# Two-layer hybrid decoder: last mixer projection regrouped by token tile, router weights loaded first, final norm ahead of the overflow branches

## The edit

- Last projection, both layers: unit 0 is taken with both tiles, units 1 to 3 with tile 0, then units 1 and 2 with tile 1, the transposes of tile 0, and unit 3 with tile 1. Tile 0's norm comes before tile 1 is added; the first splits of the next stage move behind parts of the norms.
- Router: its weights are loaded at the start, into a buffer of their own; tile 0's 16 products follow the last projection, tile 1's the transposes of tile 1, each into its own bank.
- End: every pass adds, norms and stores its result itself, in quarters of 512 columns, and the branches (now nested) come after.

```diff
@@ -101,7 +101,8 @@
         psum = ctx.enter_context(nc.psum_tensor("psum", [P, 8, 512], F32))
...
@@ -326,6 +326,9 @@
             return q % 4, q // 4
         gate_end, up_end = (4, 12, 24, 34), (8, 16, 28, 36)
+        finished = y_back[:, :, 0, :]
+        squares = y_back[:, :, 1, :]
         flat = psum[:, :, :].rearrange("p b c -> p (b c)")
         GATE, UP, DOWN, TURN = 0, 1024, 2048, 3072
...
@@ -429,15 +432,27 @@
             def expert_stream(half):
                 each_expert(sp, half, expert_units)
-            expert_stream(0)
-            sp.wait_ge(most_ready, 1)
-            for half in range(1, PASSES):
+            def store_out(half):
+                if half:
+                    sp.wait_ge(stored, 64 * half)
+                for t in range(TT):
+                    for a in range(2):
+                        sp.wait_ge(out_ready, 4 * half + 2 * t + a + 1)
+                        sp.dma_start(out[0, t * P:(t + 1) * P, 512 * a:512 * a + 512], finished[:, t, 512 * a:512 * a + 512]).then_inc(stored, 16)
+            def rest(half):
                 with sp.If(sp.value_load(most_i[0:1, 0:1], min_val=0, max_val=T) > CAPACITY * half):
                     expert_stream(half)
-            for t in range(TT):
-                sp.wait_ge(out_ready, 2 * t + 2)
-                sp.dma_start(out[0, t * P:(t + 1) * P, :], hn[:, t, :]).then_inc(stored, 16)
-            sp.wait_ge(stored, 16 * TT)
+                    store_out(half)
+                    if half + 1 < PASSES:
+                        rest(half + 1)
+                    sp.wait_ge(stored, 64 * (half + 1))
+            expert_stream(0)
+            store_out(0)
+            sp.wait_ge(most_ready, 1)
+            rest(1)
+            sp.wait_ge(stored, 64)
         @block.gpsimd
...
@@ -479,6 +494,7 @@
             pool.dma_start(rope_sb[:, :, :, :], rope.rearrange("(t p) (a b) -> p t a b", p=P, a=3)).then_inc(rope_landed, 16)
             pool.dma_start(pos_b, cmp_pos.rearrange("l v (c a) d -> (l v c) (a d)", a=2)).then_inc(posb_landed, 16)
             pool.dma_start(sb_b, sgu_b.rearrange("l g t -> (l g) t")).then_inc(posb_landed, 16)
+            pool.dma_start(rw[:, :, :], router_w[0].rearrange("(k p) e -> p k e", p=P)).then_inc(rw_landed, 16)
             for L in range(LAYERS):
@@ -537,7 +553,6 @@
                     pool.wait_ge(x_cleared, 16 * EXPERTS)
             pool.wait_ge(h_mixed, 4)
-            pool.dma_start(rw[:, :, :], router_w[0].rearrange("(k p) e -> p k e", p=P)).then_inc(rw_landed, 16)
             load_gain(4, final_norm_g)
             nc.gpsimd.iota(slot_no[:, :], pattern=[[1, P]], base=0, channel_multiplier=0,
                            allow_small_or_imprecise_dtypes=True).then_inc(consts, 1)
...
-                    act.wait_ge(written[t], counts[t])
-                    nc.scalar.activation(hn[:, t, :], h[:, t, :], ACT.Square, accum_out=ssq[:, t:t + 1]).then_inc(act_sum, 1)
-                    sums[0] += 1
-                    act.wait_ge(act_sum, sums[0])
-                    root(t)
+                    norm_root(t, written[t], counts[t])
+            def norm_root(t, written, count):
+                act.wait_ge(written, count)
+                nc.scalar.activation(hn[:, t, :], h[:, t, :], ACT.Square, accum_out=ssq[:, t:t + 1]).then_inc(act_sum, 1)
+                sums[0] += 1
+                act.wait_ge(act_sum, sums[0])
+                root(t)
             sums = [0]
-            def transposed(n, bank, dst, ready):
-                for b in range(4):
+            def transposed(n, bank, dst, ready, quarters=range(4)):
+                for b in quarters:
                     act.wait_ge(hnT_done, 4 * n + b + 1)
                     k = 4 * (b % 2)
                     nc.scalar.activation(dst[:, k:k + 4, b // 2 * P:(b // 2 + 1) * P],
...
@@ -763,11 +786,19 @@
                     act.wait_ge(merged, 4 * L + b + 1)
                     nc.scalar.activation(xT_hi[:, 2 * b:2 * b + 2, :].rearrange("p a t -> p (a t)"),
                                          gates[:, 2 * b:2 * b + 2, :].rearrange("p a t -> p (a t)"), ACT.Copy).then_inc(mg_hi, 1)
-                split_to(min(base + MIX_UNITS + 1, MOE_U - 1))
-                norm_roots([h_mixed] * 2, [2 * L + 1, 2 * L + 2])
+                split_to(base + MIX_UNITS - 1)
+                load_sqrt()
+                norm_root(0, h_mixed, 2 * L + 1)
                 if L == 0:
-                    transposed(1, 4, xT_hi, xT_hi_ready)
+                    split_to(FFN_U)
+                    transposed(1, 4, xT_hi, xT_hi_ready, range(2))
+                else:
+                    transposed(3, 4, xTf, xTf_ready, range(2))
+                norm_root(1, h_mixed, 2 * L + 2)
+                if L == 0:
+                    transposed(1, 4, xT_hi, xT_hi_ready, range(2, 4))
+                    split_to(FFN_U + 1)
                     def group(g, i, par, w=512):
...
@@ -831,18 +862,22 @@
                     turned(i, STEPS - 1)
                 each_expert(act, half, expert)
                 load_sqrt()
-                act.wait_ge(h_added, half + 1)
+                act.wait_ge(sq_ready, half + 1)
+                root(0)
+                act.wait_ge(h_added, 4 * half + 4)
+                nc.scalar.activation(squares[:, 1, :], h[:, 1, :], ACT.Square, accum_out=ssq[:, 1:2]).then_inc(act_sum, 1)
+                sums[0] += 1
+                act.wait_ge(act_sum, sums[0])
+                root(1)
+            def rest(half):
+                with act.If(act.value_load(most_i[0:1, 0:1], min_val=0, max_val=T) > CAPACITY * half):
+                    expert_pass(half)
+                    if half + 1 < PASSES:
+                        rest(half + 1)
             expert_pass(0)
             act.wait_ge(most_ready, 1)
-            for half in range(1, PASSES):
-                with act.If(act.value_load(most_i[0:1, 0:1], min_val=0, max_val=T) > CAPACITY * half):
-                    expert_pass(half)
-            nc.scalar.activation(hn[:, 1, :], h[:, 1, :], ACT.Square, accum_out=ssq[:, 1:2]).then_inc(act_sum, 1)
-            act.wait_ge(sq_ready, 1)
-            root(0)
-            act.wait_ge(act_sum, sums[0] + 1)
-            root(1)
+            rest(1)
         @block.vector
...
-            def norm(n, ready):
-                dve.wait_ge(gain_landed, 16 * (n + 1))
+            def norm(n, ready, dst=hn):
                 for t in range(TT):
+                    norm_tile(n, t, ready, dst)
+            def norm_tile(n, t, ready, dst=hn):
+                    dve.wait_ge(gain_landed, 16 * (min(n, 4) + 1))
                     dve.wait_ge(rt_ready, 2 * n + t + 1)
                     step(V.reciprocal(rstd[:, t:t + 1], rstd[:, t:t + 1]))
                     for a in range(0, D, 512):
-                        V.scalar_tensor_tensor(out=hn[:, t, a:a + 512], in0=h[:, t, a:a + 512], scalar=rstd[:, t:t + 1],
+                        V.scalar_tensor_tensor(out=dst[:, t, a:a + 512], in0=h[:, t, a:a + 512], scalar=rstd[:, t:t + 1],
                                                in1=gain[:, a:a + 512], op0=ALU.mult, op1=ALU.mult).then_inc(ready, 1)
-            def transposed_lo(n, bank):
-                for b in range(4):
+            def transposed_lo(n, bank, quarters=range(4)):
+                for b in quarters:
                     dve.wait_ge(xT_hi_ready, 4 * n + b + 1)
                     k = 4 * (b % 2)
                     o = (slice(None), slice(k, k + 4), slice(b // 2 * P, (b // 2 + 1) * P))
...
@@ -1060,16 +1099,22 @@
                     if b:
                         merged_lo(b - 1)
                 merged_lo(3)
-                split_to(min(base + MIX_UNITS + 1, MOE_U - 1))
+                split_to(base + MIX_UNITS - 1)
                 dve.wait_ge(tile0_done, 2 * L + 1)
                 add_tile(0, 0).then_inc(h_mixed, 1)
+                dve.wait_ge(h_mixed, 2 * L + 1)
+                norm_tile(2 * L + 1, 0, hn_ready)
+                if L == 0:
+                    split_to(FFN_U)
+                    transposed_lo(1, 4, range(2))
                 dve.wait_ge(unit_used, base + MIX_UNITS)
                 add_tile(1, 2).then_inc(h_mixed, 1)
                 dve.wait_ge(h_mixed, 2 * L + 2)
-                norm(2 * L + 1, hn_ready)
+                norm_tile(2 * L + 1, 1, hn_ready)
                 if L == 0:
...
@@ -1217,15 +1262,20 @@
                     dve.wait_ge(spreadT_done, 2 * half + c + 1)
                     V.tensor_copy(spread[:, :, c * P:(c + 1) * P], flat[:, TURN:TURN + len(SPREADS) * P].rearrange("p (n c) -> p n c", c=P)).then_inc(spread_ready, 1)
-                def add():
+                def finish():
                     dve.wait_ge(h_combined, 4 * half + 4)
-                    for t, scattered in enumerate((tile0_scattered, scatter_done)):
-                        dve.wait_ge(scattered, half + 1)
+                    for t in range(TT):
                         for n in range(2):
```

(116 more changed lines are left out.)

## The computation

```python
def reference(x, norm1_g, w_in, sgu_norm_g, ..., final_norm_g):
    h = x
    for layer in range(DEPTH):                                   # DEPTH = 2
        hn = rmsnorm(h, norm1_g[layer])
        h = h + hybrid_mixer(hn, ...)                            # ends in merged @ w_out, 1024 x 1024
        hn = rmsnorm(h, norm2_g[layer])
        j = layer // 2
        if layer % 2 == 0:
            h = h + swiglu(hn, ffn_w_gate[j], ffn_w_up[j], ffn_w_down[j])
        else:
            h = h + moe_swiglu(hn, router_w[j], moe_w_gate[j], moe_w_up[j], moe_w_down[j])
    return rmsnorm(h, final_norm_g)

def moe_swiglu(h, router_w, w_gate, w_up, w_down):
    logits = h @ router_w                                        # 1024 x 8
    top_val, top_idx = lax.top_k(logits, 2)
    wts = jax.nn.softmax(top_val, axis=-1)
    gate = jnp.sum(jax.nn.one_hot(top_idx, 8) * wts[..., None], axis=-2)
    ...                                                          # per expert: silu(x w_gate) * (x w_up) * gate, then w_down (3584 wide)
```

## Baseline

| | before |
|---|---|
| time, median of 3 | 1544.96 us (1542.87 to 1545.35) |
| profiled execution, own time | 1550.99 us |
| span of the profile | 1549.1 us, mean granted clock 0.984 |
| TensorE busy | 1504.9 us, 97% |
| VectorE, ScalarE, GpSimd busy | 405.3, 359.5, 84.8 us |
| HBM over the span | 303 GB/s, 459.99 MB read |
| expert stage | from 620 us to 1536 us |

### Profiler output for the unedited kernel

One profiled execution on the slowest core, in us unless ns is written; L12 is line 12 of the kernel. 1 busy time (PEld: TensorE's weight loads), 2 busy tenths in 40 slices (PEclk: granted clock), 3 DMA queues, 4 the chain that ended last, 5 costly groups with the idle time before them and its releaser, 6 DMA issues.

```text
span 1549.1 us, 43571 instructions
## 1 busy us (share of the span) xinstructions
PE 1504.9 (97%) x20646; PEld 1092.1 (70%) x20646; DVE 405.3 (26%) x434; ACT 359.5 (23%) x416; POOL 84.8 (5%) x114
## 2 busy tenths in 40 slices
PE   7999999999999988999999999999999999999996
PEld 6999789999899977565665665665656655655553
DVE  4565754543655572000000000000000000000003
ACT  4655553433565552000000000000000000000001
POOL 2010310000101030200000000000000000000100
PEclk9999999999999997999999999999999999999998
DMA  9763475554756336899999999999999999999991
GB/s 337 224 229 114 125 241 190 176 191 156 248 163 231 114 130 261 335 402 359 389 402 398 378 402 404 381 402 402 380 394 408 374 399 408 376 400 408 392 395 60
DMA packets 175703, 471.62 MB, mean 304 GB/s; under 512 B 9005, under 2 KB 64965, under 8 KB 175520
## 3 DMA queue, kind: packets, MB, share of 16 engines
q1 hardware_dynamic: 170064, 449.45, 77.6%
q0 software_dynamic: 5456, 19.34, 3.8%
HBM read 459.99 MB, written 9.04 MB: 303 GB/s over the span
## 4 chain that ended last, share of the span: by engine, by line
PE 93%; DMA 3%; DVE 2%; POOL 1%; ACT 1%; issue 1%; SPq 0%; DVEq 0%; ACTq 0%
PE psum L1638 31%; PE psum L1703 18%; PE psum L283 10%; PE psum L284 10%; PE psum L285 10%; PE psum L1655 5%; DMA deep<-in_moe_w_gate 2%; PE psum L1681 1%; POOL gates L528 1%; DMA raw<-in_w_in 1%; DMA rw<-in_router_w 1%; DVE hn L874 1%; PE psum L1377 0%; PE psum L1590 0%; PE psum L1620 0%
## 5 line engine op out<-in xcount | busy, mean ns | idle before, releaser
L1638 PE MATMUL psum<-deep,sel 128*32 128x256 f32 x6144 | 343.9, 379 | 1.1 <-DMA deep<-in_moe_w_gate 1.1
L1638 PEld LDWEIGHTS psum<-deep,sel 128*32 128x32 f32 x6144 | 197.8, 110 | 133.2 <-issue 2.9
L283 PE MATMUL psum<-xT_hi,w_hi 128*128 128x256 f32 (+1 forms) x800 | 227.4, 284 | 8.2 <-DVE xT_lo L882 8.2
L273 DVE TENSOR_TENSOR w_lo<-raw,w_hi 128x2048 fp32r<-128x2048 f32 (+3 forms) x88 | 197.9, 2254 | 118.1 <-ACT w_hi L266 118.0
L284 PE MATMUL psum<-xT_lo,w_hi 128*128 128x256 f32 (+1 forms) x800 | 225.1, 281 | 0.0
L285 PE MATMUL psum<-xT_hi,w_lo 128*128 128x256 f32 (+1 forms) x800 | 225.0, 281 | 0.0
L266 ACT ACTIVATE w_hi<-raw 128x2048 fp32r<-128x2048 f32 (+3 forms) x88 | 163.8, 1862 | 87.4 <-PE psum L285 76.3
L1638 PE MATMUL psum<-raw,sel 128*32 128x256 f32 x3072 | 174.6, 379 | 1.1 <-DVE sel L1146 1.1
L1703 PE MATMUL psum<-raw,eT 128*32 128x256 f32 x3072 | 168.7, 379 | 0.0
L283 PEld LDWEIGHTS psum<-xT_hi,w_hi 128*128 128x128 f32 (+1 forms) x800 | 151.5, 189 | 10.2 <-DVE xT_lo L882 9.0
L816 ACT ACTIVATE e_silu<-psum 128x768 f32<-128x768 f32 x24 | 19.5, 811 | 586.2 <-PE psum L1638 586.2
(11 more groups left out here) (291 smaller groups left out, 1244.8 us busy)
## 6 DMA issues: line engine op xcount, KB each, us to landing
deep<-in_moe_w_up SPq DMA_DIRECT2D x80, 1024.0 KB, 18.2
deep<-in_moe_w_gate SPq DMA_DIRECT2D x64, 1024.0 KB, 16.3
raw<-in_moe_w_down SPq DMA_DIRECT2D x64, 1024.0 KB, 17.2
raw<-in_moe_w_gate SPq DMA_DIRECT2D x48, 1024.0 KB, 18.7
deep<-in_moe_w_down SPq DMA_DIRECT2D x48, 1024.0 KB, 15.7
raw<-in_w_in SPq DMA_DIRECT2D x36, 1024.0 KB, 6.0
raw<-in_moe_w_up SPq DMA_DIRECT2D x32, 1024.0 KB, 16.7
raw<-in_ffn_w_gate SPq DMA_DIRECT2D x10, 1024.0 KB, 5.4
```

The costliest lines, as they stand in the source:

```text
L273: nc.vector.tensor_tensor(w_lo[0:parts, u % SPLIT, 0:n], raw[0:parts, u % RAW, 0:n], w_hi[0:parts, u % SPLIT, 0:n].bitcast(F32), ALU.subtr ...
L283: nc.tensor.matmul(o, lhs[0], rhs[0], start=start, stop=False)
L1638: last = M.matmul(flat[LANES * t:LANES * t + LANES, bank + 256 * r:bank + 256 * r + 256], sel[:, kk, LANES * g:LANES * g + LANES], w[:, c, ...
```

## On the chip

New time over old: 0.9944, so faster.

The changed kernel takes 1536.9 us (median; 1535.2 to 1541.4) beside 1546.7 us before (1542.1 to 1550.3). The ratio is 0.9944, 95% interval 0.9929 to 0.9958: 8.7 us faster, with 6.5 to 11.0 inside the interval. The two medians are 9.8 us apart; the gains named in this document are taken from the ratios. The direction was forecast, the size was not: 15 us were forecast, to 1530, and the time lies outside the range of 1525 to 1536.

The account below looks back on a forecast made before the run. It took TensorE to bound the kernel, busy 97% of the span, with the experts' DMA share at 1.02. Routing 10, layer 0 minus 1 and tail 6 summed to 15 us saved: 1530 us, range 1525 to 1536.

Parts of the forecast that it names:

- the routing term: Layer 1's routing: early router weights, tile 0's products placed ahead and a higher clock save 10 us before the experts.
- the expert stage was to shift whole: Experts: the weight ring fills before they start at 610 us, so their stage moves earlier by the whole routing gain.
- Layer 0 was forecast to lose 1 us: Layer 0: the feed-forward needs both tiles, so the moved transposes only cost, 1 us.
- The tail was forecast at 6 us: Kernel end: squares and norm directly follow the additions, the branch goes under the store, leaving out about 6 us.
- The rival that was named: Experts' DMA holds their stage's end, moved products wait and slow in both layers, stores lengthen the tail: 1549 us; slower 0.02.

## Looking back

### Why the forecast of 15 us was wrong, and 8.7 us came

**The main cause of the gain: the router no longer waits for its weights, TensorE spends less of the stretch ahead of the experts at the lower clock, and the final norm no longer stands behind the branches.** With the router's weights loaded at the start and nothing else changed, the kernel was 4.9 us faster (interval 1.2 to 8.5); with the new tail and nothing else, 5.1 us (1.4 to 8.7). With both, in the old order of the projection, it took 1538.0 us, and with the new order too 1537.9 us on the same chip. So the two small parts account for the timed gain, and the reordering of the projection, by far the largest part of the diff, shows none (4 us of it aren't excluded by the intervals). The traces weigh the two parts otherwise: the first expert product starts 8.3 us earlier in the mean of two traces each, while the shorter tail stands against an expert stage that is about as much longer (both below).

**The step that failed: the routing term, forecast at 10 us.** It was read from one trace, in which the router's weights landed 8.28 us after their issue and the clock in the 20 us from 600 was 0.60. Against that trace it came true: the router's last product was forecast to end at 600.1 us and ended at 600.7, and the experts started 11.0 us earlier. But that trace was a dear one. From the first product of the last projection to the first expert product it has 53.6 us. Two other traces with the same program up to there have 48.7 (the kernel before, again) and 48.9 (only the tail changed); the weights landed there after 6.2 and 6.5 us. The changed kernel has 42.5 and 42.6. So the stretch gives 6.3 us against those two, 11.1 against the trace that was read and 7.9 against the mean of the three. Of the 4.9 us between the two traces of the kernel before, 0.8 lie in the projection, 2.1 ahead of the router and 2.1 in the small products behind it, which run at the low clock for longer. The mechanism was right: with its weights there, the router ran at 0.11 to 0.14 us a product instead of 0.219.

The Trainium skill, in "DMA: Bandwidth & Descriptors" (Anatomy of one DMA), gives a fixed cost of about 2.0 us for a transfer issued by GpSimd. The traces here don't come near it: this case's load of 32 KB, issued into the full weight stream, took 6.2 to 8.3 us, and moved to the start of the kernel, among other loads, still 6.4 to 6.5.

**The second step that failed: the expert stage was to shift whole, because the ring of weights would be full before the experts start.** The ring wasn't: in both traces of the changed kernel the last of its first 14 loads landed at 611.5 us, 2.5 after the first expert product. The stage starts 11.0 us earlier in the first pair of traces and ends 7.8 us earlier. In the changed kernel's two traces it takes 913.2 and 914.6 us, in the two of the kernel before 910.1 and 909.5: about 4 us given back. They are waits for weights, nearly all for a gate weight ahead of the same 144 products, in the last two experts, with products at the lower clock behind them; before, only the last expert waited (1.1 and 0.5 us). Behind one of these waits the 144 products took 9.50 us for 7.98. The median landing time of a 1 MB load grows in every trace from about 11 us in the first expert to about 18 or 19 in the last ones, with the DMA share at 1.02.

Why the stage is longer is open. With the changed kernel's experts delayed by 11 us, to start at 619.4 and 620.7 us, it took 910.4 and 911.6 us, 2.9 less, which speaks for the earlier start. But with only the tail changed the experts started at 616.1 us and the stage took 914.1, where the kernel before started at 614.5 and took 909.5. Sorted by tail, the three traces with the old one have 909.5 to 910.8 us, with starts from 612.3 to 620.0, and the five with the new one and no delay 913.2 to 914.6, with starts from 604.2 to 616.1. So the new tail's program may lengthen the stage as well as the earlier start; no run parts the two. The delay cost 9.4 us timed, 5.7 to 13.1, which doesn't part 8 from 11 either.

**Layer 0 was forecast to lose 1 us.** The first two traces have the first feed-forward product at 212.25 and 212.39 us: nothing.

**The tail was forecast at 6 us and gave 5.1 to 5.3 in the traces.** From the first product of the last scatter to the end it takes 19.0 and 18.9 us before, 13.7 and 13.8 after. Between the last addition and the square behind it lay 2.0 us, now 0.03; tile 0's square, which started 4.3 us after the last addition, now lies between the additions. That all of it reaches the time isn't shown. From the first expert product to the end of the span, stage and tail together, the kernel before has 929.1 and 928.4 us, the one with only the tail changed 927.7, the changed one 926.9 and 928.4: 1 us or so less. The time of the kernel with only the tail changed has 1.4 to 8.7 us, which reaches down to that.

**The sum, from the traces:** 6.3 to 7.9 from routing, 5.1 from the tail, 4.1 given back by the experts, is 7.3 to 8.9 us; timed were 8.7 (6.5 to 11.0). The forecast had 10 + 6 - 1 = 15.

**The rival that was named** (the expert stage holds its end, the projection stalls, the tail grows, 1549 us) came true in a small part only: 3 to 4 us of the first, nothing of the others.

**Why one trace misled.** The kernel before ran from 1540.0 to 1553.8 us within one batch of 23, more than the change is worth. The mean granted clock of the fastest was 0.993, of the slowest 0.983. A hundredth of 1547 us is 15 us (an estimate from these two numbers), so the clock can carry the whole 13.8 us. The traces show one place where it differs, behind the waits of about 3.6 us ahead of the last projection of each layer's mixer. In one execution the granted clock there was 1.00 (2.4 GHz), in another 0.76 and 0.89, a mix of both levels, with the same instructions and the same wait ahead; from 180 to 190 us that is 44 products for 34. The Trainium skill, in "TensorE: Matmul & The Clock Gate" (Part 1: The HAM clock gate), calls the number of slow products at the start of a kernel run-variable; the traces here show the like after a wait inside the kernel, 44 products against 34. A term taken from clock-dependent rows of one execution carries that scatter with it.

### What to carry to other kernels

A small load that is issued late, just ahead of its use, and a chain of branches ahead of the final norm cost microseconds that no busy share shows; a buffer of its own with an early load, and the branches behind the store, are small edits, each about 5 us faster here when timed alone. Before a gap is priced, ask whether its length hangs on a landing time or on the clock after an idle stretch: then a second trace of the same kernel is worth more than a finer sum from the first. Where a streaming stage runs at a DMA share of 1.0, let the range of the forecast hold a longer stage: here 3 to 4 us came back as waits near its end. And look at what a shorter piece does to the stage beside it, not at the piece alone.

### What the runs showed of the hardware

- A 32 KB load issued while 1 MB loads were queued landed after 6.2, 6.5 and 8.3 us in three executions of the same front. Issued at 7.5 us, among the first loads of the kernel (DMA share 1.10 from 7.5 to 14 us), it took 6.4 to 6.5 us in seven traces.
- After the same idle stretch of about 3.6 us, TensorE's granted clock from 560 to 575 us was 1.00, 0.89 or 0.77 by execution; the execution with 1.00 had come to that place 4 to 6 us earlier than the others.
- The new order kept the clock at 1.00 from 592 to 612 us in three of its four traces (0.91 in the fourth), where the old order with early router weights had 0.74, 0.74 and 0.83. From the first product of the projection to the first expert product it took 42.5 and 42.6 us, the old order 42.6, 45.7 and 46.6, and the medians on one chip were still equal, 1537.9 and 1538.0 us; with intervals of about 0.2% each way, a gain of 4 us isn't excluded, and where it goes is open.
